# Handovers between the blocks of a transformer kernel: a weight part behind the norm, a norm by tile, an earlier position bias, the output from another queue

## The edit

Five edits. The low part of the following block's second chunk is no longer made ahead of the residual updates; it is made after the norm. ScalarE still makes that chunk's high part where it did. In the double norm, reciprocal, scaling, squares and variance go tile by tile, and no longer by halves with both reciprocals first. The position bias is made at the start of layer 0 and no longer after its first FFN. The final norm goes by tile too, and its four output transfers are issued from ScalarE's queue in place of GpSimd's.

```
 # TensorE, layer()
+                if not c.layer:
+                    bias_toeplitz()
                 norm()
                 ffn(2)
                 mix_chunk.append(c.chunk)
                 c.mix = 0
-                if not c.layer:
-                    bias_toeplitz()
                 norm()
 # ScalarE, norm()
-            def norm(nt, source, a_of=None, b_of=None, ahead=None, midway=None):
+            def norm(nt, source, a_of=None, b_of=None, ahead=None, midway=None, by_tile=False):
                 for q in range(2 * nt):
-                    n, t_ = divmod(q, nt)
+                    t_, n = divmod(q, nt) if by_tile else divmod(q, nt)[::-1]
 # ScalarE, layer(l)
-                norm(2, "residual", lambda t_: gains2[:, 3 * l, :], lambda t_: None)
+                norm(2, "residual", lambda t_: gains2[:, 3 * l, :], lambda t_: None, by_tile=l == 0)
 # ScalarE, after layer(1) and the last norm
+            for t_ in range(2):
+                for n in range(2):
+                    cols = slice(n * N, (n + 1) * N)
+                    act.wait_ge(out_done, 2 * t_ + n + 1)
+                    act.dma_start(out[0, t_ * P:(t_ + 1) * P, cols], xn[:, t_, cols]).then_inc(stored, 16)
 # VectorE, ffn(): ahead(j)
-                    elif then_ffn and j + 3 < BLOCK + 2:
-                        low(c.block + 1, j + 3 - BLOCK)
-                    elif then_mix is not None and j + 3 < BLOCK + 2:
-                        mix_low(then_mix, j + 3 - BLOCK)
+                    elif then_ffn and j + 3 == BLOCK:
+                        low(c.block + 1, 0)
+                    elif then_mix is not None and j + 3 == BLOCK:
+                        mix_low(then_mix, 0)
 # VectorE, layer(l)
+                norm(2, bias_toeplitz if l == 0 else None)
+                low(c.block, 1)
+                ffn(2, halved, then_mix=l)
                 norm(2)
-                ffn(2, halved, then_mix=l)
-                if l == 0:
-                    bias_toeplitz()
-                norm(2)
+                mix_low(l, 1)
                 mix_low(l, 2)
 # VectorE, block_norm()
                 for t_ in rstds(2):
-                    pass
-                for n in range(2):
-                    for t_ in range(2):
-                        if again and (n, t_) == (1, 1):
-                            first_vars(2)
+                    for n in range(2):
                         cols = slice(n * N, (n + 1) * N)
                         dve.scalar_tensor_tensor(out=dst[:, t_, cols], in0=X[:, t_, cols], scalar=rstd[:, t_:t_ + 1],
                                                  in1=gain[:, cols], op0=ALU.mult, op1=ALU.mult).then_inc(done, 1)
+                    if again:
+                        dve.wait_ge(squares, c.squares + 2 * t_ + 1)
+                        dve.tensor_scalar(var[:, t_:t_ + 1], ss[:, 0, t_:t_ + 1], EPS, None, ALU.add).then_inc(var_done, 1)
 # GpSimd, at the end
-            for n in range(2):
-                for t_ in range(2):
-                    cols = slice(n * N, (n + 1) * N)
-                    gp.wait_ge(out_done, 2 * n + t_ + 1)
-                    gp.dma_start(out[0, t_ * P:(t_ + 1) * P, cols], xn[:, t_, cols]).then_inc(stored, 16)
             gp.wait_ge(stored, 64)
```

## The computation

```
def second_block(x, ...):
    for l in range(2):
        x = x + 0.5 * swiglu(rmsnorm(x, ffn1_norm[l]), gate, up, down)      # hidden 2816
        h = rmsnorm(x, mix_norm[l])
        proj = h @ w_in[l]
        ... sparse attention with a relative position bias (rel_table), gated linear attention ...
        x = x + y @ w_out[l]
        x = x + 0.5 * swiglu(rmsnorm(x, ffn2_norm[l]), gate, up, down)
    return rmsnorm(x, final_norm)
```

## Where the time went without the edit

| | |
|---|---|
| time, median of 3 runs (range) | 2517.67 us (2512.25 to 2520.01) |
| profiled execution, its time | 2515.03 us |
| profiled execution, its span | 2513.3 us |
| TensorE (PE) busy | 2424.2 us, 96% |
| VectorE (DVE) busy | 1422.5 us, 57% |
| ScalarE (ACT) busy | 1151.6 us, 46% |
| GpSimd (POOL) busy | 15.3 us, 1% |
| mean granted TensorE clock | 0.991 |

### Profiler output for the unedited kernel

The page is one execution under the profiler, slowest core; times in us unless marked ns, Lnnn a source line. Parts: engine busy times, 40 slices in busy tenths (PEclk is TensorE's granted clock), DMA queues, the critical chain, the costliest instruction groups (busy, mean ns, idle before and its releaser), DMA issues.

```text
span 2513.3 us, 33003 instructions
## 1 busy us (share of the span) xinstructions
PE 2424.2 (96%) x13542; PEld 2007.6 (80%) x13542; DVE 1422.5 (57%) x2035; ACT 1151.6 (46%) x1602; POOL 15.3 (1%) x47
## 2 busy tenths in 40 slices
PE   6999999999999989998999999999999999999998
PEld 4777788888878777887888887788888888777887
DVE  3222233746655667666666467566666654756665
ACT  4211232534532335445444468554454445864444
POOL 0000000000000000000000000000000000000000
PEclk9999999999999999999999999999999999999999
DMA  8654222323521224554454733345545545335553
GB/s 320 237 224 178 97 88 100 134 78 124 188 82 66 85 84 150 194 184 167 169 186 183 256 138 145 118 168 190 195 168 184 191 183 189 126 111 176 184 185 133
DMA packets 57653, 399.64 MB, mean 159 GB/s; under 512 B 7785, under 2 KB 8305, under 8 KB 10016
## 3 DMA queue, kind: packets, MB, share of 16 engines
q1 hardware_dynamic: 52704, 383.80, 42.1%
q10 hardware_dynamic: 3688, 9.02, 1.0%
q0 software_dynamic: 1120, 4.78, 0.5%
HBM read 396.52 MB, written 2.63 MB: 159 GB/s over the span
## 4 chain that ended last, share of the span: by engine, by line
PE 90%; DVE 5%; ACT 3%; DMA 1%; issue 1%; POOL 0%; SPq 0%; ACTq 0%; DVEq 0%
PE pair L466 82%; DMA ring<-in_stream 1%; DVE ring_parts L2039 1%; PE pair L797 1%; PE pair L592 1%; DVE ring_parts L2031 1%; PE pair L1213 1%; ACT mix_high L1419 1%; PE pair L780 1%; PE pair L1185 1%; PE pair L934 1%; PE pair L575 1%; PE pair L1199 1%; PE pair L744 0%; ACT arena L1370 0%
## 5 line engine op out<-in xcount | busy, mean ns | idle before, releaser
L466 PE MATMUL pair<-xT_parts,ring_high 128*128 128x512 f32 x2112 | 745.7, 395 | 3.3 <-DVE xT_parts L2023 3.3
L466 PE MATMUL pair<-xT_parts,ring_parts 128*128 128x256 f32 (+2 forms) x2448 | 693.9, 298 | 14.4 <-DVE ring_parts L2039 12.1
L2031 DVE TENSOR_TENSOR ring_parts<-ring,ring_high 128x2048 fp32r<-128x2048 f32 x198 | 453.6, 2292 | 160.6 <-ACT ring_high L1407 160.5
L466 PEld LDWEIGHTS pair<-xT_parts,ring_parts 128*128 128x128 f32 (+1 forms) x2448 | 460.8, 188 | 63.3 <-issue 25.4
L466 PEld LDWEIGHTS pair<-xT_parts,ring_high 128*128 128x128 f32 x2112 | 383.9, 188 | 79.2 <-issue 4.0
L1407 ACT ACTIVATE ring_high<-ring 128x2048 fp32r<-128x2048 f32 x198 | 378.1, 1911 | 97.6 <-DMA ring<-in_stream 97.4
L1451 ACT ACTIVATE arena<-pair 128x512 f32<-128x512 f32 x110 | 66.0, 600 | 309.0 <-PE pair L466 309.0
L2039 DVE TENSOR_TENSOR ring_parts<-ring,mix_high 128x2048 fp32r<-128x2048 f32 x68 | 153.5, 2286 | 67.9 <-ACT mix_high L1419 67.9
L466 PE MATMUL pair<-ring_parts,xT_parts 128*128 128x512 f32 (+1 forms) x448 | 175.7, 392 | 0.9 <-DVE rows L2247 0.9
L466 PE MATMUL pair<-mix_high,xT_parts 128*128 128x512 f32 (+1 forms) x576 | 172.9, 383 | 0.0
L466 PE MATMUL pair<-ring_parts,g_high 128*128 128x512 f32 x440 | 171.4, 390 | 0.0
(11 more groups left out here) (368 smaller groups left out, 3896.3 us busy)
## 6 DMA issues: line engine op xcount, KB each, us to landing
ring<-in_stream SPq DMA_DIRECT2D x338, 1024.0 KB, 4.8
xn<-in_mods SPq DMA_DIRECT2D x14, 1024.0 KB, 6.6
arena<-in_mods SPq DMA_DIRECT2D x14, 1024.0 KB, 9.0
arena<-in_bT ACTq DMA_DIRECT2D x1, 1536.0 KB, 10.2
bias_scratch<-bias_row POOLq DMA_DIRECT2D x1, 1536.0 KB, 9.4
X<-in_x ACTq DMA_DIRECT2D x1, 1024.0 KB, 11.9
X<-in_ctx ACTq DMA_DIRECT2D x1, 1024.0 KB, 16.4
arena<-in_bT ACTq DMA_DIRECT2D x1, 1024.0 KB, 8.2
```

The lines of the kernel that those rows point to most:

```text
L466: m = pe.matmul(o, l, r, start=start, stop=stop)
L2031: dve.tensor_tensor(out=ring_r[:, slot].rearrange("p a b -> p (a b)"), in0=w, in1=high[:, slot, :], op=ALU.subtract).then_inc(low_ready, 1)
```

## On the chip

Run time stayed within half a per cent, down by 0.41%.

The changed kernel took 2507.26 us (median of 9 runs, 2503.29 to 2508.91), the kernel before 2515.11 us (median of 9 runs, 2512.25 to 2520.02). The ratio is 0.9959, with a 95% interval of 0.9950 to 0.9968: faster by 0.4%, or 7.85 us between the medians. The profiled execution has a span of 2504.5 us against 2513.3 us, 8.8 us less.

What follows compares the result with a forecast made beforehand. TensorE, busy 96% of the span, was taken as the bound. Terms of 2.7 + 0.25 + 3.0 + 2.0 = 8.0 us, plus 0.4 us for the clock, gave 2509.3 us, range 2504 to 2515.

Steps and rivals of the forecast that it cites:

- The wait at the single handovers: Three handovers between blocks with one norm: of 2.2 us leaving VectorE ahead of the residual updates, 0.9 us counts at each.
- The handover with the double norm: Handover with two norms: VectorE paces it, so the full 2.2 us count; with the norm by tile 3.0 us.
- the norm by tile: Double norm: tile order fills the 1.17 us in which VectorE waited for the second tile's root; 0.8 us counted.
- The moved subtraction is hidden: After the norm: 2.29 us on VectorE ahead of a chunk TensorE needs later, hidden with about 1 us to spare.
- the strongest way to no gain: Subtraction late to four second chunks, 1 to 2 us each, and bias transfers delaying weight chunks: about 2516, even 2520 us.
- The end: Kernel's end: about 0.8 us from the final norm by tile and 1.2 us from ScalarE's output queue, 2.0 us together.
- The bias: First single handover: the position-bias copy leaves VectorE's work there, about 0.25 us more.
- The clock: After a handover: shorter TensorE idle may spare part of the half-clock stretch, where 32 transposes took 6.50 us; 0.4 us added.

## Review

### Why the prediction was right

Forecast were 2509.3 us, in a range of 2504 to 2515 us: 8.4 us less than 2517.67 us, the median of three runs of the kernel before. Measured were 2507.26 us against 2515.11 us, 7.85 us less between the medians of nine (ratio 0.9959, 0.9950 to 0.9968). The 2 us between forecast and measured time come from those three runs, which lay 2.6 us above the median of nine. The main cause is that the subtraction for the second weight chunk, 2.29 us on VectorE, no longer stands ahead of the residual updates at the four handovers between blocks, so that TensorE waits less for the diagonals of the next norm. Alone on the kernel before it brought the ratio to 0.9976 (0.9966 to 0.9986). With it alone put back, the rest of the change came to 0.9994 (0.9984 to 1.0004), and the four stretches that hold these handovers, each cut at TensorE's first product after a norm, grew by 7.6 us.

**The wait at the single handovers, the three with one norm.** The forecast said that of the 2.2 us only 0.9 us count at each, because behind the subtraction the updates wait for the down product anyway. Right. From the square-root table load to the last update it took 9.97 us, now 9.09 us, and that row now waits for TensorE. With the subtraction put back and TensorE kept busy in the idle, so that its clock stayed up, the three handovers were longer than the changed kernel's by 0.97, 0.95 and 1.02 us.

**The handover with the double norm.** Here two norms follow each other. The forecast said that the full 2.2 us count there, since two VectorE operations for each update pace it, and 0.8 us more for the norm by tile. Measured were 2.23 us with the moved subtraction alone, and 1.09 us for the order, 3.28 us in all for 3.0 us forecast: with the double norm by halves again TensorE waited 6.45 us in place of 5.41 us. The order was taken 0.3 us too small, for of the VectorE idle of 1.17 us only 0.26 us, a wait for ScalarE's squares, were left.

**The moved subtraction is hidden.** The forecast gave it about 1 us to spare, and had its being late as the strongest way to no gain, together with weight chunks delayed by the earlier bias transfers. Neither came. TensorE's waits for a mixer's low weight parts were 13.9 us before and 14.0 us after, and it never waited for an FFN's low parts. It waited for a chunk from DMA four times in each kernel, all in the first 990 us, and the bias transfers start at 1187.34 us. How much time the subtraction has to spare was not measured.

**The end.** 2.0 us forecast for the final norm by tile and the outputs from ScalarE's queue, 2.28 us measured. With the outputs by tile but still from GpSimd's queue the stretch from the third residual update to the end was 9.7 us, between 10.6 us before and 8.4 us after: 0.9 us for the order (0.8 us forecast), 1.3 us for the queue (1.2 us forecast). The Trainium skill, "DMA: Bandwidth & Descriptors", section Specifications, states a first-byte latency of about 1 us for transfers issued from GpSimd and about 0.6 us from ScalarE or SyncE. The trace agrees in direction; its 1.3 us is more than that difference, and so is the 0.8 us of it that stand behind the last issue.

**The bias.** Forecast 0.25 us for its copy leaving VectorE's list. The stretch of layer 0's first FFN was 189.80 us with the subtraction moved alone and 189.39 us with the whole change, so 0.4 us for the bias product and copy. It was not taken alone. With the subtraction still in place the same move had no gain there: all of the change but the moved subtraction took 191.42 us in this stretch, the kernel before 190.91 us.

**The clock, a term that was mis-sized.** The forecast added 0.4 us for a shorter half-clock stretch, and pointed for it at the double norm, where 32 transposes took 6.50 us. There nothing came: 6.45 us after the change. It came at one of the single handovers: layer 1's first FFN gained 2.48 us, of which about 1.4 us are the clock. Before, its transposes took 5.46 us after 2.32 us of idle,

```profile
2037.62 5.46 PE L592 MATMUL pair<-diag,X 128*128 128x128 f32 x32 [2.32 <-DVE diag L2010]
```

and now 4.21 us after 1.18 us. With the subtraction put back and eight unused products in the idle they took 3.95 us at a granted clock of 1.00, where with the idle they took 5.47 us at 0.54. That filling was worth 1.06, 0 and 1.38 us at the three handovers of that kernel.

Part of this was given back in the profiled execution, in layer 0's mixer, 1.53 us longer than before with the same wait of 2.8 us in it. Windows over that wait and the 3 us behind it (stretch, its length, busy time and count of PE, PEld, DVE, ACT and POOL, granted clock, share of DMA, GB/s), of the kernel before:

```profile
1411.10:1413.90 2.80, 0.14 (x4) 0.00 (x0) 2.27 (x1) 0.49 (x1) 0.00 (x0) 1.00 0.85 301
1413.90:1417.00 3.10, 2.93 (x25) 2.96 (x26) 0.48 (x3) 1.92 (x1) 0.00 (x0) 1.00 1.19 431
```

and of the changed kernel:

```profile
1406.20:1409.10 2.90, 0.18 (x4) 0.00 (x0) 2.30 (x2) 0.53 (x1) 0.00 (x0) 1.00 0.92 331
1409.10:1412.10 3.00, 2.90 (x15) 2.93 (x16) 0.62 (x2) 1.91 (x1) 0.00 (x0) 0.59 1.05 423
```

The same wait, and behind it 25 products in one and 15 in the other: the granted clock is 1.00 and 0.59. Full speed is 2.4 GHz and half is 1.2 GHz, so 0.59 is a stretch mostly at the lower level. The Trainium skill, "TensorE: Matmul & The Clock Gate", section "What's actually happening", has it that a gate lets through all or half of the 2.4 GHz pulses by how busy the array has been. The shares of 0.50 to 1.00 agree.

The eight profiles, of the two kernels and six variants of them, show that this loss goes with the clock and with none of the edits. With the 16 mixers cut into pieces of 3 us, the time that the clock took away (one less the granted share, times 3 us, over the pieces below 0.97) was 1.7, 3.4 or 5.1 us. The five mixers with 1.7 us took 275.5 to 275.7 us, the nine with 3.4 us took 276.9 to 277.6 us, and the two with 5.1 us took 278.7 us. Layer 0's mixer had 1.7 us before and 3.4 us in the changed kernel, and 5.1 us with the subtraction moved alone.

So the clock's net share in the 7.85 us is known only loosely. That the total was met so closely is in part luck: in the profiles the handovers and the end gave 10.5 us where 8.0 us and 0.4 us for the clock were forecast, and the two mixers, for which nothing was forecast, took 1.7 us back.

### What to carry to other kernels

Where an in-order engine has work for the next block ahead of the last updates of this one, read off how long those updates wait for their other input: only the part of the work beyond that wait is on the path (0.95 us of 2.2 us at three places, 2.2 us at the fourth, where that engine itself set the pace). Idle of TensorE costs more than its length when the clock falls behind it, so cutting a wait of 2.3 us in half can give twice what the row of the wait says. To price changes of 1 us in a kernel of 2500 us, compare stretches between fixed instructions in the traces, and set their granted clocks beside them; the executions were up to 4 us apart before the first edited instruction.

### What the runs showed that was not expected

- The same idle does not always cost the clock. Over eight profiles, 14 rows of transposes followed an idle of 1.77 to 2.32 us; eight of them took 5.39 to 5.59 us, six took 3.96 to 4.21 us. Of 31 that followed an idle of 1.03 to 1.18 us none took over 4.22 us.
- Being busy in the profile did not hold the clock: it fell from 1.00 to 0.50 while TensorE was making 6.05 us of products of 33 rows by 8 columns without a pause, and it stood at 1.00 when 1.95 us of 128x128 products filled a 2.3 us idle. The two places differ in the length of the wait as well, so that the shape of the products is the reason is not shown.
- The two mixers lose time to the clock in equal portions: 275.5 to 275.7 us, 276.9 to 277.6 us or 278.7 us, with one, two or three portions of 1.7 us, and the same mixer in different profiles has different numbers of them.
- The start of an execution, which no edit touched, was up to 4 us apart: the first product of the first block's last FFN came at 995.07 to 999.23 us.
